# A weight stream whose rows of up to 8192 bytes go as packets of at most 4096 bytes

## The edit

Every slab's transfer is given an upper bound of 4096 bytes for the length of one run, so that a longer row is cut into two. Nothing else changes: the order, the slots, the waits and the bytes are the same.

```diff
@@ -50,6 +50,7 @@
 
 RING = 12
 SLAB = 2 * D
+RUN = 4 * D
 KV_W = KV_LORA + 2 * B_ROPE + 2 * P
 Q_W = A_HEADS * A_HD + Q_LORA
 
@@ -301,7 +302,7 @@
                 if at >= RING:
 
                     sp.wait_ge(*read_by[at - RING])
-                sp.dma_start(ring[:, at % RING, 0:width], weights[name][i]).then_inc(slab_in[at % RING], 16)
+                sp.dma_start(ring[:, at % RING, 0:width], weights[name][i], max_dma_last_dim=RUN).then_inc(slab_in[at % RING], 16)
 
             for c in range(DOWN_PIECES - 1):
                 sp.wait_ge(y_done, c + 1)
```

## The computation

```python
mod = jax.nn.silu(c) @ w_ada[l] + b_ada[l]
shift1, scale1, gate1, shift2, scale2, gate2 = jnp.split(mod[:, None, :], 6, axis=-1)

u = rms_norm(h, g_mix[l]) * (1.0 + scale1) + shift1
proj = u @ w_in[l]
qa, ka, va, q_lat, kv_lat, gpre_a, gpre_b = jnp.split(proj, IN_SPLITS, axis=-1)
y_a = sliding_window_gqa(qa, ka, va, g_q_a[l], g_k_a[l], sinks_a[l], rel_bias) @ w_br_a[l]
y_b = latent_attention(q_lat, kv_lat, g_q_lora[l], g_kv_lora[l], w_q_up[l], w_kv_up[l],
                       g_q_b[l], g_k_b[l]) @ w_br_b[l]
merged = jax.nn.sigmoid(gpre_a) * y_a + jax.nn.sigmoid(gpre_b) * y_b
h = h + gate1 * (merged @ w_out[l])

u = rms_norm(h, g_ffn[l]) * (1.0 + scale2) + shift2
f = (jax.nn.silu(u @ w_ffn_gate[l]) * (u @ w_ffn_up[l])) @ w_ffn_down[l]
h = h + gate2 * f
```

## The kernel as it stood

| what | before |
|---|---|
| time, median of 3 executions | 265.73 us (265.0 to 268.68) |
| span of the profiled execution, slowest core | 264.6 us |
| spans of the 8 cores | 261.3 to 264.6 us |
| TensorE busy | 217.6 us (82%) |
| VectorE busy | 88.8 us (34%) |
| packets of all transfers | 14013 |
| mean rate of all transfers | 325 GB/s |
| slab transfers of 1024 KB (rows of 8192 bytes) | 65 |
| slab transfers of 768 or 896 KB (rows of 6144 or 7168 bytes) | 15 |
| slab transfers of 512 or 256 KB (rows of 4096 or 2048 bytes) | 6 |

### One profiled run, no edit

The page is one execution under the profiler, slowest core; times in us unless marked ns, Lnnn a source line. Parts: engine busy times, 40 slices in busy tenths (PEclk is TensorE's granted clock), DMA queues, the critical chain, the costliest instruction groups (busy, mean ns, idle before and its releaser), DMA issues.

```text
span 264.6 us, 2246 instructions; the slowest of 8 cores (261.3 to 264.6 us)
## 1 busy us (share of the span) xinstructions
PE 217.6 (82%) x867; PEld 80.5 (30%) x867; DVE 88.8 (34%) x176; ACT 50.9 (19%) x96; POOL 20.4 (8%) x21
## 2 busy tenths in 40 slices
PE   1998796999999899999647694898877988877785
PEld 0332232344244334566311221232111222211134
DVE  0247999532314848992341203110100020100004
ACT  2344312334543123230200004100000100100000
POOL 2002995000000000000000000000000000000000
PEclk9999599999999999998858887688888888888888
DMA  6999999999999999999999999999999999999991
GB/s 154 269 343 353 325 350 346 305 351 347 339 337 313 331 350 343 334 359 333 333 359 341 342 338 346 311 315 346 342 346 344 341 350 344 338 346 339 324 301 61
DMA packets 14013, 85.93 MB, mean 325 GB/s; under 512 B 1670, under 2 KB 2350, under 8 KB 5681
## 3 DMA queue, kind: packets, MB, share of 16 engines
q1 hardware_dynamic: 13540, 85.27, 95.9%
q0 software_dynamic: 112, 0.27, 0.5%
q10 hardware_dynamic: 350, 0.25, 0.3%
HBM read 85.50 MB, written 0.27 MB: 324 GB/s over the span
## 4 chain that ended last, share of the span: by engine, by line
DMA 52%; PE 29%; DVE 12%; ACT 3%; SPq 2%; issue 1%; DVEq 0%; ACTq 0%
DMA ring<-w_ffn_gate 24%; PE bank L722 15%; DMA ring<-w_down 12%; DMA ring<-w_br 9%; DVE junk L524 8%; DMA ring<-w_ada 7%; PE bank L802 2%; PE bank L803 2%; PE bank L857 1%; PE bank L913 1%; PE bank L914 1%; PE bank L949 1%; PE bank L779 1%; PE bank L938 1%; SPq L304 1%
## 5 line engine op out<-in xcount | busy, mean ns | idle before, releaser
L722 PE MATMUL bank<-ring,u 128*64 128x512 f32 (+2 forms) x288 | 73.9, 639 | 10.6 <-DMA ring<-w_ffn_up 5.1
L524 DVE CUSTOM_DVE_ANT_0 junk<-ring,csilu,lane 128x1024 f32<-128x1024 f32 x32 | 47.0, 1469 | 16.2 <-DMA ring<-w_ada 15.6
L722 PEld LDWEIGHTS bank<-ring,u 128*64 128x64 f32 x288 | 26.1, 152 | 54.8 <-issue 23.4
L722 PE MATMUL bank<-ring,fT 128*64 128x512 f32 (+1 forms) x136 | 25.5, 521 | 7.2 <-DMA ring<-w_down 5.9
L699 DVE TENSOR_TENSOR sg<-sg,bank 128x512 f32<-128x512 f32 (+1 forms) x3 | 1.9, 642 | 52.1 <-ACT sg L501 52.1
L327 POOL TENSOR_TENSOR u<-u,rs 128x512 f32<-128x512 f32 x8 | 17.1, 2172 | 0.1
L503 ACT ACTIVATE fT<-bank 128x512 f32<-128x512 f32 (+1 forms) x3 | 1.7, 563 | 75.3 <-PE bank L1007 75.3
L722 PEld LDWEIGHTS bank<-ring,fT 128*64 128x64 f32 x136 | 9.2, 154 | 22.8 <-DMA ring<-w_down 11.5
L722 PE MATMUL bank<-ring,csb 128*64 128x512 f32 x64 | 15.5, 605 | 0.0
L759 PE MATMUL bank<-ring,u 128*128 128x256 f32 x16 | 6.4, 483 | 5.2 <-issue 2.6
L722 PE MATMUL bank<-ring,oAT 128*64 128x512 f32 x16 | 5.6, 859 | 6.1 <-DMA ring<-w_br 6.1
(11 more groups left out here) (180 smaller groups left out, 185.9 us busy)
## 6 DMA issues: line engine op xcount, KB each, us to landing
ring<-w_ada SPq DMA_DIRECT2D x16, 1024.0 KB, 18.2
ring<-w_down SPq DMA_DIRECT2D x9, 1024.0 KB, 29.4
ring<-w_gate SPq DMA_DIRECT2D x8, 1024.0 KB, 20.7
ring<-w_ffn_gate SPq DMA_DIRECT2D x8, 1024.0 KB, 33.1
ring<-w_ffn_up SPq DMA_DIRECT2D x8, 1024.0 KB, 32.0
ring<-w_ga SPq DMA_DIRECT2D x4, 1024.0 KB, 12.1
ring<-w_gb SPq DMA_DIRECT2D x4, 1024.0 KB, 12.6
ring<-w_br SPq DMA_DIRECT2D x4, 1024.0 KB, 21.6
```

Of the source, the lines that this page charges most:

```text
L524: product = nc.vector.tensor_tensor_reduce(out=junk[:], in0=w[:, n * D:(n + 1) * D], in1=csilu[:], scale=1.0, scalar=bcol[:, b_at + at + k ...
L722: last = mm(dst[half * T:(half + 1) * T, 0:n], left, w[:, half * n:(half + 1) * n], start=start, stop=stop)
```

## Timing with the edit

Run time went up by 2.2%.

| what | before | after |
|---|---|---|
| median of all 4 executions beside each other | 267.21 us | 272.56 us |
| ratio, 95% interval | | 1.0223 (1.0174 to 1.0273) |
| span of the profiled execution, slowest core | 264.6 us | 269.1 us |
| packets of all transfers | 14013 | 24253 |
| mean rate of all transfers | 325 GB/s | 319 GB/s |

On the time before of 265.73 us that is 5.9 us. The medians of this table contain one disturbed execution of each kernel; the ratio leaves these out.

A forecast was written before the change was run, and what follows sets the result against it. The prediction took the rate of the weight transfers through one ring as the bound. Its sum was 265.7 us plus 0 to 2 us for packets, giving 266.3 us, between 262.5 and 271.5 us.

The forecast's parts named there:

- The transfers bound the kernel: Weight stream through one ring: transfers end 52% of the chain of waits, queue busy 95.9%; each ns per packet adds 0.64 us.
- The count: Weight transfers with rows above 4096 bytes: 80 are cut, giving 10,240 more packets, 640 for each of 16 engines.
- A packet has no fixed cost that can be seen: Transfer engines, stretch from 208 to 226 us: fixed cost bounded only at about 11 ns, read as near nothing; 0 to 2 us added.
- The way to the other side: Transfer engines pay about 11 ns per further packet, all on the path: about 272.5 us; chance 0.14 for slower by over 2%.
- The queue counts packets: Weight queue: if its limit counts packets, about half the bytes are in flight, some 15 us ahead; no wait gets longer.
- Shorter packets might make the cores share the memory more evenly: Memory shared by the cores: a possible gain, unsized, that no row shows; chance 0.06 for faster by over 2%.

## Afterwards

### Why the prediction was wrong

The main cause of the outcome is the number of packets. Each one holds its transfer engine for about 8 ns beyond its bytes in these kernels, and for 10 ns on one core alone, and the transfer engines are what bounds this kernel, so every such ns lies on the path. The change adds 640 packets to each of the 16 engines; it made the kernel slower by 2.2% (1.0174 to 1.0273), 5.9 us. With runs of 2048 bytes, 1,848 packets more than before, the kernel took 5.6% more, 14.9 us: the loss follows the packets, at 9.2 ns (7.2 to 11.3) and 8.0 ns for each. Eight cores that did nothing but load slabs of 1 MB ran, away from the starts and ends, at 339.5 GB/s with packets of 8192 bytes, 332.6 with 4096 and 319.6 with 2048, 8.0 ns a packet, and so at the rates of the whole kernels. One core alone, with the other seven idle, had 423, 410 and 387 GB/s, or 9.8 and 9.6 ns a packet. Which part of a packet's way takes this time, in the engine or at the memory, stays open.

- *The transfers bound the kernel, and every ns of fixed cost in a packet adds 0.64 us.* Right. The transfer engines' queue is busy for 95.9% of the span before and 95.8% after (up to 250 us the engines are full in both; from 250 to 264 us their share is 0.62 before). TensorE's granted clock was higher in the profiled execution after (0.955 and not 0.870 of full speed as its mean on the slowest core) and its busy time fell by 14.2 us, and the kernel became slower all the same: slower matmuls are not behind the loss.
- *The count: 80 transfers are cut, 10,240 packets more, 640 for each engine.* Right to the packet: the queue went from 13,540 to 23,780.
- *A packet has no fixed cost that can be seen; 0 to 2 us for it.* This is the step that failed. It rested on the stretch from 208 to 226 us before, where packets of 6144 bytes ran at 344 GB/s between neighbours of 8192 bytes at 346 and 339. From the same readings the prediction had worked out that a cost up to 11 ns could hide there, and then took "near nothing" as the best reading of them, and 0 to 2 us, or at most 3 ns a packet, without a further reason; 5.9 us or 9.2 ns was measured. A comparison that cannot show a cost below 11 ns says nothing for 0 over 9. Its bound was too tight besides: 11 ns would show as 1%, but the two neighbours differ by 2%, behind which 22 ns could hide. Nor would more cores have helped. From 209 to 224 us the eight cores of the kernel before read 342.8 GB/s on average, against 341.9 from 180 to 206 us and 340.3 from 230 to 250 us, where a cost of 9 ns should have made the middle one the lowest, by 0.8%. What holds the answer is a reading of one long stretch on every core: 338 to 340 GB/s before on all eight, 332 or 333 after. That needs the kernel after; before it, the whole interval of 0 to 7 us that the prediction had itself worked out should have stood in the sum, and the range should have reached past 272.7 us.
- *The way to the other side: about 11 ns for each further packet, all of it on the path, about 272.5 us.* This is the mechanism that came true, with 9.2 ns in place of 11. That the median of 272.56 us lies so near to 272.5 is luck: before's own median beside it was 267.21 us, and 2.2% on 265.73 us gives 271.7 us. The measured median fell above the upper end of the range, 271.5 us, which lay below this rival's own time.
- *The queue counts packets, about half as many bytes are in flight, and no wait gets longer for it.* Half right. The bytes in flight fell, though by a quarter and not by half: a slab landed 22.1 us after its issue and not 29.6 us. And it cost nothing. With the packets of before and at most 6 MB in flight, a landing after 17.1 us, the kernel took 266.87 us beside 266.70 us, ratio 0.9997 (0.9974 to 1.0020). With the stream alone on one core, 4096-byte packets took 63.89 us at 6 MB in flight and 63.96 and 64.48 us at up to 12.
- *Shorter packets might make the cores share the memory more evenly.* No run shows any such gain. Before and after, the eight cores' rates lie within 2 GB/s of each other.

The Trainium skill has a rule that bears on the failed step. Its page "DMA: Bandwidth & Descriptors", section "Why small descriptors are slow (HBM only)", names a fixed overhead of about 3 cycles in each packet inside a transfer engine, 27% for a descriptor of 256 bytes, and finds it worth joining descriptors (here each contiguous piece, called a packet above) only at 256 bytes or less. The direction agrees with this case. No run here streams weights in pieces of 256 bytes or joins any, but cutting 8192 bytes to 4096 still lost 2.2%, and to 2048 bytes 5.6%. Where the stream sets the end, the measurement decides, and pieces of several KB are not yet free.

### What to carry to other kernels

In a kernel whose transfer engines are full for the whole span, count the packets on each engine and give each about 8 ns beyond its bytes (one core alone: 10 ns): a run of 8192 bytes that is cut in two costs 2% of its transfer. Leave long contiguous rows whole, since cutting them shortened nothing here; but a deep queue was not needed either, as 6 MB in flight did as well as 10 MB. When a comparison of stretches can't exclude a cost, carry its whole interval into the sum, with the spread of the stretches as the least that can hide, and read rates over a long stretch on all cores rather than over 20 us on one.

### What the runs showed of the hardware that was not expected

- The cost of a packet stays for the most part where the cores slow each other. In the middle of a stretch one core alone loaded 8192-byte packets at 423 GB/s; with all eight they had 339.5 GB/s on average. If the shared memory were a limit with slack behind it in the transfer engines, a few ns in an engine should have vanished behind it. With 8 cores they did not: 8.0 ns a packet against 10 alone. Why is open. On the two rates, the Trainium skill, page "DMA: Bandwidth & Descriptors", section "Measured (HBM→SBUF, 128 partitions, SWDGE, issued from GpSimd)", gives 425 GB/s for one core alone and roughly 358 GB/s to each where both cores of a memory domain stream. Alone, the runs here agree (423 GB/s); with eight cores they are 5% lower.
- The queue held some 10 MB of 8192-byte packets and some 7.4 MB of 4096-byte ones (landings 29.6 and 22.1 us after the issue, at 340 and 333 GB/s). This is neither the same number of bytes nor the same number of packets (77 and 112 for each engine), and what its limit counts stays open.
